# Banded attention's query projection as seven block products, behind keys and values

### What does this kernel compute?

```python
# first block, x of 512 tokens x 1024: gated recurrence, convolution and attention, then experts
x = first_block(...)
# second block, two layers: latent attention, then banded attention, each with a feed-forward
for i in range(2):
    mod = silu(c) @ w_ada[i] + b_ada[i]
    sh1, sc1, gt1, sh2, sc2, gt2 = split(mod, 6)
    h = rmsnorm(x, g_mix[i]) * (1 + sc1) + sh1
    y = mla(h, ...) if i == 0 else swa(h, ...)
    x = x + gt1 * y
    h = rmsnorm(x, g_mlp[i]) * (1 + sc2) + sh2
    x = x + gt2 * (square(relu(h @ w_ff1[i])) @ w_ff2[i])
return rmsnorm(x, g_final)

def swa(h):                       # 16 query heads, 4 key heads, head width 64, window 128
    qkv = h @ w_qkv + b_qkv       # 1024 -> 1024 queries, 256 keys, 256 values
    # each block of 128 queries against its own and the previous block of keys
    s = q . k / 8 - slope[head] * distance, masked to 0 <= distance < 128
    m = max(s.max(), sink);  p = exp(s - m);  p = p / (p.sum() + exp(sink - m))
    return (p @ v) @ w_o + b_o
```

### What was edited?

Keys and values are projected first, the queries after them as two groups of seven block products (`N_SQ`, `N_SQ + 1`), with their biases added in the eviction and the end sums. The order of the weight stream follows. The block sums of `hT` and of the weights are made by VectorE; the 32 modulation steps are split into runs of 10, 5, 6, 5 and 6 between them. The bias tables and the addition of the output bias to `xT` go to GpSimd. The three attentions use one set of eight semaphores, with counts that continue from one attention to the next.

```diff
-N_SWO = N_MWO + 2
+N_SQ = N_MWO + 2
+N_SWO = N_SQ + 2
...
-            return gt[:, j:j + 2, :], gt[:, j + 2:j + 4, :]
+            tiles = gt if n < N_SQ else qn
+            return tiles[:, j:j + 2, :], tiles[:, j + 2:j + 4, :]
...
-            return qn, T_w, 20 if n < N_SWO else 24
+            if n < N_SQ:
+                return qn, T_w, 20
+            return (hT, T_s, 24) if n < N_SWO else (qn, T_w, 28)
...
-            a_s, a_m, a_e, a_n, a_t, a_c, a_v, a_o = (sem(f"{name}_{x}") for x in
-                ("s", "m", "e", "n", "t", "c", "v", "o"))
...
+        a_s, a_m, a_e, a_n, a_t, a_c, a_v, a_o = (sem(f"att_{x}") for x in
+            ("s", "m", "e", "n", "t", "c", "v", "o"))
...
-                        pe.wait_ge(a_e, u - 1)
+                        pe.wait_ge(a_e, u0 + u - 1)
...
+        T_s = [area(at, KH, HN) for at in (8192, 9216, 12288, 13312)]
...
-        v_ok = sem("v_ok")
+        v_ok, bias_ok = (sem(n) for n in ("v_ok", "bias_ok"))
 
         def swa_qkv_pe(pe):
             pe.wait_ge(n_r, NR[8] + 2)
             mod_sum(pe, 3)
-            for j in range(12):
-                g, su = G_SQKV + j, U_SQKV + 2 * min(j // 4, 2)
-                if j < 10:
-                    gemm(pe, g, g, su, 0, ((j % 4) * P,), hT, ready=NM[8] if j == 0 else None)
+            for j in range(4):
+                g = G_SQKV + j
+                if j < 2:
+                    gemm(pe, g, g, U_SQKV, 0, (j * P,), hT, ready=NM[8] if j == 0 else None)
                 else:
-                    t0 = (j - 10) * 2 * P
-                    gemm_tok(pe, g, g, su, hT, (t0, t0 + P), 256, 256)
-                if j in (3, 7, 11):
-                    pend[0] += 2
+                    t0 = (j - 2) * 2 * P
+                    gemm_tok(pe, g, g, U_SQKV, hT, (t0, t0 + P), 256, 256)
+            pend[0] += 2
+            pe.wait_ge(evac_done, G_SQKV + 4)
+            for n in (N_SQ, N_SQ + 1):
+                for i in range(1, 8):
+                    part_pe(pe, n, i)
+                quad_done(n)
             flush(pe)
 
         def swa_qkv_act(act):
-            for j in range(12):
+            for j in range(4):
                 g = G_SQKV + j
-                if j < 10:
-                    dst = qn[:, j, :] if j < 8 else kl2[:, j - 8, :]
-                    evac(act, g, g, dst, func=ACT.Identity, bias=V[:, V_BQKV + j:V_BQKV + j + 1])
+                if j < 2:
+                    evac(act, g, g, kl2[:, j, :], func=ACT.Identity, bias=V[:, V_BQKV + 8 + j:V_BQKV + 9 + j])
                 else:
-                    evac(act, g, g, VK2[:, 2 * (j - 10):2 * (j - 10) + 2, :], w=256)
+                    evac(act, g, g, VK2[:, 2 * (j - 2):2 * (j - 2) + 2, :], w=256)
+            for n in (N_SQ, N_SQ + 1):
+                part_copy(act, n, 0)
+                part_copy(act, n, 1)
+                act.wait_ge(p_p, 7 * n + 5)
+                for t in range(2):
+                    j = 4 * (n - N_SQ) + t
+                    ins = nc.scalar.activation(qn[:, j, 0:HN], part_bank(0)[:, t, :], ACT.Identity,
+                                               bias=V[:, V_BQKV + j:V_BQKV + j + 1])
+                ins.then_inc(p_c, 1)
+
+        def query_ends(v, n):
+
+            j = 4 * (n - N_SQ)
+            u0, u1 = part_u(n, 0), part_u(n, 1)
+
+            def biased(j0, cols, src):
+                for t in range(2):
+                    ins = nc.vector.scalar_tensor_tensor(qn[:, j0 + t, cols], u1[:, t, :],
+                                                         V[:, V_BQKV + j0 + t:V_BQKV + j0 + t + 1], src[:, t, :],
+                                                         ALU.add, ALU.add)
+                return ins
+
+            v.drain()
+            biased(j + 2, slice(HN, T), u0)
+            v.wait_ge(p_p, 7 * n + 6)
+            biased(j, slice(HN, T), part_bank(1)).then_inc(p_d, 1)
+            v.wait_ge(p_p, 7 * n + 7)
+            biased(j + 2, slice(0, HN), part_bank(2)).then_inc(p_d, 1)
 
         def swa_qkv_dve(v):
-            for n in range(16):
-                nc.vector.tensor_scalar(BT[:, n // 4, n % 4, :], C[:, C_DIST:C_DIST + 2 * P],
-                                        C[:, C_SLOPE + n:C_SLOPE + n + 1], None, ALU.mult)
-            mod_steps(v, 3, 0, 32)
-            mod_end(v, 3, ((6, 80, V_GMLP + 8),))
-            v.wait_ge(evac_done, G_SQKV + 10)
+            v.wait_ge(n_mod, NM[8] + KT)
+            block_sums(v, hT, T_s)
+            sums_dve(v, N_SQ)
+            mod_steps(v, 3, 0, 10)
+            v.wait_ge(evac_done, G_SQKV + 2)
             for g in range(4):
                 r0 = (g % 2) * 64
                 for e in range(2):
                     nc.vector.tensor_copy(KP2[64 * e:64 * e + 64, g, :], kl2[r0:r0 + 64, g // 2, :])
-            nc.vector.tensor_tensor(st8[:, 0:KT], mod2[:, 64:64 + KT], V[:, V_BO:V_BO + KT], ALU.mult)
-            v.drain()
-            for j in range(KT):
-                nc.vector.tensor_scalar(xT[:, j, :], xT[:, j, :], st8[:, j:j + 1], None, ALU.add)
             v.wait_ge(in_pool, POOL_SWA)
             nc.vector.tensor_scalar(snk[:, 1, :], snk[:, 0, :], -1.0, None, ALU.mult)
-            v.wait_ge(evac_done, G_SQKV + 12)
+            v.wait_ge(evac_done, G_SQKV + 4)
             nc.vector.tensor_tensor(VK2[:, :, :], VK2[:, :, :], bvs.unsqueeze(1).broadcast_to([P, NT, 256]),
                                     ALU.add)
+            done = 10
+            for n in (N_SQ, N_SQ + 1):
+                last_sum_dve(v, n)
+                mid_dve(v, n, 0)
+                mid_dve(v, n, 1)
+                if n == N_SQ:
+                    sums_dve(v, n + 1)
+                mod_steps(v, 3, done, 5)
+                query_ends(v, n)
+                if n == N_SQ:
+                    mod_steps(v, 3, done + 5, 6)
+                done += 11
+            mod_steps(v, 3, 26, 6)
+            mod_end(v, 3, ((6, 80, V_GMLP + 8),))
+            nc.vector.tensor_tensor(st8[:, 0:KT], mod2[:, 64:64 + KT], V[:, V_BO:V_BO + KT], ALU.mult)\
+                .then_inc(mods_ok, 1)
             v.drain().then_inc(v_ok, 1)
+            v.wait_ge(bias_ok, 1)
+
+        def bias_tables(pool):
+
+            for n in range(16):
+                ins = nc.gpsimd.tensor_scalar(BT[:, n // 4, n % 4, :], C[:, C_DIST:C_DIST + 2 * P],
+                                              C[:, C_SLOPE + n:C_SLOPE + n + 1], None, ALU.mult)
+            ins.then_inc(bias_ok, 1)
+
+        def output_bias(pool):
+
+            pool.wait_ge(mods_ok, 3)
+            for j in range(KT):
+                ins = nc.gpsimd.tensor_scalar(xT[:, j, :], xT[:, j, :], st8[:, j:j + 1], None, ALU.add)
+            ins.then_inc(bias_ok, 1)
...
+            bias_tables(pool)
             tiles(100, 128)
+            output_bias(pool)
...
             swa_qkv_pe(pe)
             pe.wait_ge(v_ok, 1)
+            pe.wait_ge(p_c, N_SQ + 2)
...
+            residual_dve(v, N_SWO, lambda j: mod2[:, 64 + j:65 + j], Vq, 9, ready=(bias_ok, 2),
...
-            parts += _chunks(a["swa_w_qkv_2"][0]) + _chunks(a["swa_w_o_2"][0])
+            qkv = _chunks(a["swa_w_qkv_2"][0])
+            parts += qkv[2:] + qkv[:2] + _chunks(a["swa_w_o_2"][0])
...
```

More of the change, by code:

```diff
@@ L666, in quad_unit @@
             if n >= N_MERGE:
-                n0, u0 = [(m, u) for m, u in ((N_MERGE, U_MERGE), (N_OUT, U_OUT), (N_MWO, U_MWO), (N_SWO, U_SWO))
+                n0, u0 = [(m, u) for m, u in ((N_MERGE, U_MERGE), (N_OUT, U_OUT), (N_MWO, U_MWO),
+                                       (N_SQ, U_SQKV + 2), (N_SWO, U_SWO))
                           if n >= m][-1]
@@ L1498, in keys_dve, with swap_halves @@
             ins.then_inc(kp_ok, 1)
-        def swap_halves(pool, gqa_scores):
+        def swap_halves(pool):
             for j in range(KT):
@@ L1504, in swap_halves @@
                 if j >= 2:
-                    pool.wait_ge(gqa_scores, 8 * (j - 1))
+                    pool.wait_ge(a_s, 8 * (j - 1))
                 elif j == 0:
@@ L1516, in build, with attention @@
         MAX, NEGMAX, SUM, RECIP, SINK = range(5)
-        def attention(name, n, nh, score, chunk, dest, groups, value, outs, exp_io, norm_io, maximum, scale,
+        a_s, a_m, a_e, a_n, a_t, a_c, a_v, a_o = (sem(f"att_{x}") for x in
+            ("s", "m", "e", "n", "t", "c", "v", "o"))
+        def attention(u0, i0, o0, n, nh, score, chunk, dest, groups, value, outs, exp_io, norm_io, maximum, scale,
                       sink=False, beside=None):
-            a_s, a_m, a_e, a_n, a_t, a_c, a_v, a_o = (sem(f"{name}_{x}") for x in
-                ("s", "m", "e", "n", "t", "c", "v", "o"))
             col = lambda what, u: stat[:, what, u % 2, 0:nh]
@@ L1535, in scores @@
                     if u >= 2:
-                        pe.wait_ge(a_e, u - 1)
+                        pe.wait_ge(a_e, u0 + u - 1)
                     score(u, S2[u % 2]).then_inc(a_s, 1)
                 def values(i):
-                    pe.wait_ge(a_c, 2 * last_unit[i] + 2)
```

(31 more changed lines are left out.)

17 lines of the change are left out of this document (8 added, 9 removed).

### Where does the old version spend its time?

One profiled execution on the slowest core, in us unless ns is written; L12 is line 12 of the kernel. 1 busy time (PEld: TensorE's weight loads), 2 busy tenths in 40 slices (PEclk: granted clock), 3 DMA queues, 4 the chain that ended last, 5 costly groups with the idle time before them and its releaser, 6 DMA issues.

```text
span 3027.7 us, 36246 instructions
## 1 busy us (share of the span) xinstructions
PE 2908.8 (96%) x14418; PEld 2184.0 (72%) x14418; DVE 1656.7 (55%) x2729; ACT 722.1 (24%) x1393; POOL 71.7 (2%) x136
## 2 busy tenths in 40 slices
PE   7999999999899999989999999999999998999998
PEld 5988888788557888844444434478888846888887
DVE  4777887365666677621111157464555467655545
ACT  4444444220672001111011022420000116200001
POOL 0000000000000111000000001000000020000000
PEclk9999999999999999999999999999999999999999
DMA  5100111021103555379999967012222270122221
GB/s 236 70 36 35 65 41 56 35 91 56 67 12 104 211 184 219 118 326 421 422 422 422 422 265 319 28 56 84 84 84 84 112 279 29 56 84 93 101 85 56
DMA packets 71751, 451.73 MB, mean 149 GB/s; under 512 B 8032, under 2 KB 10224, under 8 KB 24112
## 3 DMA queue, kind: packets, MB, share of 16 engines
q1 hardware_dynamic: 53840, 374.17, 30.9%
q0 software_dynamic: 17040, 73.18, 6.7%
q10 hardware_dynamic: 720, 2.29, 0.2%
HBM read 445.41 MB, written 2.10 MB: 148 GB/s over the span
## 4 chain that ended last, share of the span: by engine, by line
PE 85%; DVE 8%; DVEq 2%; DMA 2%; ACT 2%; issue 1%; ACTq 0%; SPq 0%
PE PS L253 78%; PE PS L1671 1%; PE PS L1556 1%; PE PS L1654 1%; DVE arena L1621 1%; DVE stat L1680 1%; DVEq L1124 1%; DMA hT<-stream 1%; PE PS L2451 1%; DMA ring<-stream 1%; DMA arena<-x 1%; PE PS L2431 1%; ACT arena L1574 0%; DVE arena L1120 0%; DVE PS L2782 0%
## 5 line engine op out<-in xcount | busy, mean ns | idle before, releaser
L253 PE MATMUL PS<-arena 128*128 128x256 f32 (+3 forms) x4960 | 982.6, 388 | 17.0 <-DVE arena L1162 8.5
L253 PEld LDWEIGHTS PS<-arena 128*128 128x128 f32 (+1 forms) x4960 | 742.8, 183 | 232.4 <-issue 146.9
L253 PE MATMUL PS<-arena,ring 128*128 128x256 f32 (+1 forms) x1992 | 466.9, 390 | 0.0
L253 PEld LDWEIGHTS PS<-arena,ring 128*128 128x128 f32 x1992 | 377.8, 190 | 73.8 <-issue 25.5
L253 PE MATMUL PS<-hT,ring 128*128 128x256 f32 (+1 forms) x1504 | 400.6, 421 | 7.2 <-ACT hT L420 6.2
L253 PEld LDWEIGHTS PS<-hT,ring 128*128 128x128 f32 x1504 | 284.4, 190 | 110.5 <-issue 77.9
L253 PE MATMUL PS<-xT,arena 128*128 128x256 f32 x1056 | 232.4, 379 | 0.0
L253 PEld LDWEIGHTS PS<-xT,arena 128*128 128x128 f32 x1056 | 200.5, 190 | 31.5 <-issue 4.8
L2203 DVE TENSOR_TENSOR arena<-arena,PS 128x512 f32<-128x512 f32 x16 | 11.0, 687 | 370.1 <-PE PS L253 370.1
L253 PE MATMUL PS<-hT,arena 128*128 128x256 f32 (+1 forms) x864 | 195.1, 442 | 0.8 <-DMA hT<-stream 0.8
L597 DVE CUSTOM_DVE_ANT_0 arena<-arena,PS 128x1024 f32<-128x1024 f32 x128 | 152.1, 1217 | 43.0 <-DMA arena<-adat 41.2
(11 more groups left out here) (312 smaller groups left out, 3018.3 us busy)
## 6 DMA issues: line engine op xcount, KB each, us to landing
ring<-stream SPq DMA_DIRECT2D x217, 1024.0 KB, 7.1
arena<-stream SPq DMA_DIRECT2D x98, 1024.0 KB, 18.3
arena<-adat POOLq DMA_DIRECT2D x88, 512.0 KB, 4.9
hT<-stream SPq DMA_DIRECT2D x32, 1024.0 KB, 18.7
arena<-adat POOLq DMA_DIRECT2D x20, 1024.0 KB, 10.8
arena<-stream SPq DMA_DIRECT2D x8, 512.0 KB, 4.4
arena<-x ACTq DMA_DIRECT2D x4, 512.0 KB, 15.3
xT<-stream SPq DMA_DIRECT2D x2, 1024.0 KB, 20.9
```

The lines of the kernel that those rows point to most:

```text
L253: ins = nc.tensor.matmul(out_, lhsT, rhs, start=start, stop=stop_, **kw)
```

### How long did it take before?

| what | value |
|---|---|
| median of three runs | 3029.17 us (3027.86 to 3033.0) |
| span of the profiled execution | 3027.7 us |
| TensorE busy | 2908.8 us, 96% |
| VectorE busy | 1656.7 us, 55% |
| ScalarE busy | 722.1 us, 24% |
| GpSimd busy | 71.7 us, 2% |
| TensorE's share of the chain that ended last | 85% |
| VectorE's share of that chain | 8% |

### What was expected?

The prediction took TensorE to bound the stage of the banded attention's projections, with VectorE deciding the rest. Its sum, -6.6 + 1 + 3.3 + 8.3 = +6 us, gave 3036 us, between 3031 and 3042.

### Faster or slower?

The edit hardly moved the run time (+0.49%).

The change made the kernel slower: a median of 3048.15 us (3044.81 to 3048.64, 4 runs) against 3030.97 us (3027.86 to 3033.0, 4 runs), a ratio of 1.0049 with a 95% interval of 1.0037 to 1.0061 (the quotient of the two medians themselves, 1.0057, lies inside it). The profiled execution has a span of 3046.8 us where the one before had 3027.7.

A forecast was written before the change was run, and what follows sets the result against it.

The forecast's parts named there:

- The direction: Whole kernel: slower; chances 0.57 for slower by over 0.2%, 0.38 for within 0.2%, 0.05 for faster by over 0.2%.
- the tail: Behind the last block product: end sum, six modulation steps, late tiles, closing sums with release; 10.3 us against 1.98 before.
- the wait between the two groups: Between the query groups' products: TensorE stalls 2.5 to 4 us while five VectorE steps precede the end sums.
- The saving on TensorE: Query projection: eight tiles, 55.0 us, become fourteen block products, 48.4 us, taking 6.6 us off TensorE.
- the wait for the key and value evictions: In the projection stage: waiting for the four key and value evictions gives about 1 us back.
- late tiles: Behind the last product: late modulation tiles add about 1 us to the six closing steps.
- GpSimd's additions beside the attention: In the attention: eight GpSimd additions to xT may disturb busy VectorE, adding 1 us or two on top.
- The rival that GpSimd's part is the loss: Experiments' theory: bias tables and additions on GpSimd alone cost 8 us or more, 3039 us or above; no chance given.
- The way out named in the prediction: Projection stage: early tiles, fitting steps, back-to-back closing; 6.6 us nearly pay for the tail, 3029 us; no separate chance.

### Why was the prediction wrong?

The direction was right: the product groups bring less than the work queued behind them costs. The size was not: 3036 us forecast, between 3031 and 3042, and 3048.15 measured. The prediction's sum gave the stage 6 us more; it took 13.7 us more (98.34 against 84.62). Of the 7.7 us that were missing, 4.8 belong to the tail behind the last product, which was mis-sized, and 3.0 to a term that was not in the sum, the products at the lower clock behind the wait between the two groups. The other terms were right within half a microsecond. What else separates the two profiled spans lies outside the stage: 1.9 us in the attention, and 3.5 us ahead of and behind both, of which 2.0 are within the scatter of executions.

**The main cause.** VectorE, not TensorE, ends the stage, and six modulation steps (each a reduction over a 512 KB tile) behind the last block product hold back the first score: TensorE stood idle for 15.04 us there, against 1.98 before. With those six steps moved into VectorE's pauses beside the first group of products, and nothing else, the idle time was 2.72 us, the stage 86.51 us instead of 98.34, and the kernel took 3037.05 us, 11.1 less.

**The saving on TensorE** (fourteen products for eight plain tiles, 6.6 us) was right: a product comes every 3.45 us in the trace after. So was the wait for the key and value evictions, forecast at 1 us, measured at 0.73.

**The wait between the two query groups** was forecast at 2.5 to 4 us and was 3.04. What was missing from the sum is what follows it: the three products behind the wait took 13.35 us instead of 10.35, at a granted clock of 0.54, mostly the 1.2 GHz level, after 3.04 us without work. The prediction put the clock at nothing. With the five steps between the groups moved away the wait was gone, the products took 10.36 us at 1.00, and the kernel 3041.44 us, 6.7 less, of which the stage shows 6.6: twice the wait. That is one wait's price and no rule: behind another wait of 3.02 us the next product lost 1.5 us, and behind 1.72 us three products lost 0.1. By the Trainium skill, page TensorE: Matmul & The Clock Gate, section "What's actually happening", the lower level is TensorE's default and activity brings the higher one. This case's trace agrees: 0.86 over the wait, 0.54 behind it and 1.00 after that.

**The tail** was the term that was mis-sized most. The prediction put an end sum of 1 us, six steps of 7.3, about 1 us for late tiles and 1 us of closing sums behind the last product, 10.3 us; it was 15.04. The sums took 2.4 us together and the steps 7.2, near what was said. The late tiles were 5.40 us in two waits instead of 1, and that is the step that failed. The 1 us had no working behind it: in the kernel before, the 32 steps had waited 23.2 us for tiles, 0.73 each, which makes 4.4 us for six. The trace shows why they had to wait. A step empties the buffer of the tile that comes four later, so the last two tiles were asked for 3.3 and 6.4 us after the last product. And the end of that product frees two 1 MB weight places, whose loads go out just then: tiles landed after 8.1 us there against 5.5 over the stage. An estimate from these times (the same requests, landing after 5.5 us) gives the slower landing about 1.2 of the 5.40 us, and the late request the rest. The stream had also stood still in the middle of the stage: VectorE ran no step from 2459.89 to 2479.85 us, and GpSimd asked for no tile between 2460.27 and 2481.37. That tiles come late beside weight loads was seen again with the steps moved forward and the tiles started early, 6.68 us of waiting at a DMA share of 0.98 and 398 GB/s; no run kept the loads away, so their share stays an estimate.

**GpSimd's additions beside the attention** were put at 1 to 2 us. VectorE's scalings there did grow (282 to 403 ns, 350 to 548 ns) and went back without the additions; the kernel took 3045.6 us then, 2.5 less, with overlapping intervals. Shortly before the attention's end the trace without them was 1.3 us ahead, so the 1 to 2 us are borne out in size, by one pair of traces. The Trainium skill, page SBUF — State Buffer, section "SBUF: two separate sides", has it that GpSimd and a VectorE instruction in a two-port mode take one shared pair of ports as an exclusive lock, and the later one is blocked. The lengthened scalings agree with that, but no run here shows the mechanism. The rival that GpSimd's part is the loss is refuted: added alone to the kernel before, it moved the time from 3033.07 to 3033.68 us (1.0004, interval 0.9995 to 1.0014).

**The way out named in the prediction** (tiles early, closing steps back to back, time as before) did not occur as such, but its core can be seen: with the closing steps moved the ratio was 1.0009 (1.0000 to 1.0019), near what was before. The stage was still 1.9 us longer than before, and the attention 2.7. When both runs of steps were moved forward it was worse again, 3041.04 us, since fifteen steps ahead of the key copies waited for tiles and made the sixth product wait 4.67 us (the stage took 90.19 us). None of the places tried was free: together the 32 steps need 39 us of VectorE and 14.7 MB of tiles through the DMA engines that also bring the weights.

### What carries over to other kernels?

Before work is taken off the engine that bounds a stage, measure how much slack the other engines have behind it: here VectorE had sat idle for 6.53 us ahead of its last operation in the stage, and the shorter form of the products, with its sums on VectorE, used up more than that. Work that only a later stage needs must not stand in an in-order queue between a product and the operation that the next product waits for, and least of all behind the last one. A wait of TensorE should be priced with the slower products behind it: here one of 3.04 us cost 6, and one of 1.72 us hardly more than itself. A stream of tiles through few buffers should be priced by when each tile can be asked for and by what else the DMA engines carry then.

### What did the runs show of the hardware?

- GpSimd took 1.36 us for a multiplication over 128x256 fp32 (16 in 21.5 us) where VectorE took 0.344, and 1.57 us for an addition over 128x512 where VectorE took 0.482. In the kernel before with GpSimd's part alone, where VectorE stood idle for 9.00 us from the end of its fourth step on, the same 16 tables took 16.8 us. Within that run one took 0.91 us in the mean while VectorE was idle and 1.17 while it was busy, so its speed goes with what VectorE does beside it.
- The attention's first 13 us were granted 0.50 in all five kernels with the additions on GpSimd beside them, whether TensorE had been idle for 15.04, 14.67, 4.78, 3.73 or 2.72 us, and held 42 matmuls. Without the additions, after 14.42 us of idle, they were granted 0.66 and held 60. Before, after 1.98 us, it was 0.74 and 60. So between 2.72 and 15.04 us the length of the idle time made no difference there, and moving the closing steps alone did not bring the clock back.
- What a wait of TensorE costs in the fp32 products behind it, each against 3.45 us for a product at 1.00: 3.04 us of waiting cost 3.0 more, 3.96 us 2.6, 4.67 us 2.4, 3.02 us 1.5, 1.72 us 0.1 and 0.88 us 0.1.
